# Streamed weights of a transformer-like block: contiguous stream, rings of single blocks, the low half on VectorE alone

**Profiler page.** The page is one execution under the profiler, slowest core; times in us unless marked ns, Lnnn a source line. Parts: engine busy times, 40 slices in busy tenths (PEclk is TensorE's granted clock), DMA queues, the critical chain, the costliest instruction groups (busy, mean ns, idle before and its releaser), DMA issues.

```text
span 176.4 us, 2551 instructions; the slowest of 8 cores (172.6 to 176.4 us)
## 1 busy us (share of the span) xinstructions
PE 154.2 (87%) x696; PEld 122.8 (70%) x696; DVE 125.2 (71%) x122; ACT 109.8 (62%) x112; POOL 109.9 (62%) x66
## 2 busy tenths in 40 slices
PE   6369999889999796999999999979979999979730
PEld 6337888667878574888888868857848868857720
DVE  0138766869499999989965856858867678576862
ACT  3246739388588174996585575696676776659130
POOL 3028202559639465799468588588588689879250
PEclk9965999999999999999999999999999999999997
DMA  4799989999999759999999999999999999991003
GB/s 106 95 397 287 200 210 316 333 347 323 318 316 332 249 145 288 282 301 321 319 320 325 342 310 357 312 331 327 333 321 319 338 331 351 335 247 64 0 0 119
DMA packets 8476, 47.93 MB, mean 272 GB/s; under 512 B 1232, under 2 KB 1360, under 8 KB 3472
## 3 DMA queue, kind: packets, MB, share of 16 engines
q1 hardware_dynamic: 8176, 47.48, 86.1%
q10 hardware_dynamic: 288, 0.30, 0.5%
HBM read 47.25 MB, written 0.52 MB: 271 GB/s over the span
## 4 chain that ended last, share of the span: by engine, by line
PE 34%; DMA 30%; DVE 10%; ACT 8%; POOL 7%; issue 6%; DVEq 1%; SPq 1%; ACTq 0%; POOLq 0%
DMA raw<-w_ff 25%; PE bank L730 23%; ACT w_hi L382 8%; POOL w_lo L353 7%; DMA halo_raw_t<-x_halo_t 5%; PE bank L757 3%; PE bank L760 3%; DVE w_lo L497 2%; PE bank L744 2%; DVE newton L520 1%; DVE scratch L598 1%; PE bank L791 1%; DVE scratch L600 1%; PE bank L790 1%; DVE part_mean L538 1%
## 5 line engine op out<-in xcount | busy, mean ns | idle before, releaser
L353 POOL TENSOR_TENSOR w_lo<-raw,w_hi 128x512 fp32r<-128x512 f32 x39 | 95.9, 2471 | 34.3 <-ACT w_hi L382 34.1
L497 DVE TENSOR_TENSOR w_lo<-raw,w_hi 128x1536 fp32r<-128x1536 f32 (+2 forms) x50 | 88.6, 1778 | 29.2 <-ACT w_hi L382 28.8
L382 ACT ACTIVATE w_hi<-raw 128x2048 fp32r<-128x2048 f32 (+2 forms) x50 | 85.1, 1711 | 32.1 <-DMA raw<-w_ff 24.7
L730 PE MATMUL bank<-w_hi,xt_hi 128*128 128x512 f32 x96 | 28.6, 411 | 3.6 <-ACT w_hi L382 3.4
L730 PE MATMUL bank<-w_lo,xt_hi 128*128 128x512 f32 x96 | 27.7, 400 | 1.1 <-DVE w_lo L497 1.1
L730 PE MATMUL bank<-w_hi,xt_lo 128*128 128x512 f32 x96 | 27.3, 398 | 0.0
L730 PEld LDWEIGHTS bank<-w_hi,xt_hi 128*128 128x128 f32 x96 | 17.6, 192 | 7.5 <-issue 4.3
L730 PEld LDWEIGHTS bank<-w_lo,xt_hi 128*128 128x128 f32 x96 | 18.2, 192 | 6.1 <-issue 2.4
L730 PEld LDWEIGHTS bank<-w_hi,xt_lo 128*128 128x128 f32 x96 | 18.5, 192 | 4.0
L730 PE MATMUL bank<-w_lo,hid_hi 128*128 128x512 f32 x60 | 16.8, 402 | 4.2 <-POOL w_lo L353 4.2
L730 PE MATMUL bank<-w_hi,hid_hi 128*128 128x512 f32 x60 | 16.4, 395 | 0.9 <-ACT hid_hi L473 0.9
(11 more groups left out here) (109 smaller groups left out, 143.3 us busy)
## 6 DMA issues: line engine op xcount, KB each, us to landing
raw<-w_ff SPq DMA_DIRECT2D x31, 1024.0 KB, 10.6
raw<-w_in SPq DMA_DIRECT2D x4, 1024.0 KB, 10.7
raw<-w_out SPq DMA_DIRECT2D x4, 1024.0 KB, 10.4
raw<-w_in SPq DMA_DIRECT2D x7, 512.0 KB, 8.8
raw<-w_ff SPq DMA_DIRECT2D x2, 512.0 KB, 8.6
relu<-x_t SPq DMA_DIRECT2D x2, 256.0 KB, 6.6
raw<-w_in SPq DMA_DIRECT2D x2, 256.0 KB, 7.6
pool_map<-pool_w SPq DMA_DIRECT2D x1, 256.0 KB, 8.4
```

The lines of the kernel that those rows point to most:

```text
L353: nc.gpsimd.tensor_tensor(w_lo[:, n % SPLIT_SLOTS, wide(3)], raw[:, n % RAW_SLOTS, wide(3)], w_hi[:, n % SPLIT_SLOTS, wide(3)].bitcast(F32 ...
L382: nc.scalar.activation(w_hi[:, n % SPLIT_SLOTS, at], raw[:, n % RAW_SLOTS, at], ACT.Copy).then_inc(w_hi_ready, 1)
L497: nc.vector.tensor_tensor(w_lo[:, n % SPLIT_SLOTS, at], raw[:, n % RAW_SLOTS, at], w_hi[:, n % SPLIT_SLOTS, at].bitcast(F32), ALU.subtract ...
L730: done = nc.tensor.matmul(target(p), stationary, moving, start=first and i == 0, stop=last and i == 3 * p.nk - 1)
```

**Starting point.**

- time, median of three (lowest to highest): 174.84 us (174.72 to 175.44)
- span of the profiled execution, slowest core (all cores): 176.4 us (172.6 to 176.4)
- busy: TensorE, VectorE, ScalarE, GpSimd: 154.2, 125.2, 109.8, 109.9 us
- bytes moved: 47.93 MB, mean 272 GB/s
- chain that ended last, by engine: PE 34%, DMA 30%, DVE 10%, ACT 8%, POOL 7%

**Task.**

```python
def reference(x, norm_mix_g, w_in, conv_w, pool_w, pool_scale, w_out,
              norm_mlp_g, w_ff1, w_ff2, norm_final_g):
    # x (1, 1024, 1024); w_in (1024, 2048); w_out (1024, 1024); w_ff1 (1024, 4096); w_ff2 (4096, 1024), all float32
    for l in range(DEPTH):                                       # DEPTH = 1
        xn = rmsnorm(x, norm_mix_g[l])
        proj = jnp.einsum('bsd,de->bse', xn, w_in[l])
        h = proj[..., 0:CONV_WIDTH]                              # CONV_WIDTH = 512
        gate_b = proj[..., CONV_WIDTH:2 * CONV_WIDTH]
        gate_c = proj[..., 2 * CONV_WIDTH:3 * CONV_WIDTH]
        v = proj[..., 3 * CONV_WIDTH:]
        y_conv = short_gated_conv(h, gate_b, gate_c, conv_w[l])  # gate_b * causal 3-tap filter of (gate_c * h)
        y_pool = multiscale_causal_pool(v, pool_w[l], pool_scale[l])  # trailing means over 2, 4, 8, 16 rows, minus the row
        y = jnp.concatenate([y_conv, y_pool], axis=-1)
        x = x + jnp.einsum('bse,ed->bsd', y, w_out[l])
        xn = rmsnorm(x, norm_mlp_g[l])
        hid = jnp.square(jax.nn.relu(jnp.einsum('bsd,df->bsf', xn, w_ff1[l])))
        x = x + jnp.einsum('bsf,fd->bsd', hid, w_ff2[l])
    return rmsnorm(x, norm_final_g)
```

**Modification.**

- The host lays the weights out as one array in the order in which the pieces are used, so every transfer reads one contiguous run.
- The raw ring is counted in blocks: 32 (8 MB) where it held five slots of four (5 MB, less where pieces are small). The split ring is 20 blocks. A transfer waits for as many blocks as it overwrites; twelve semaphores tell of landings.
- VectorE writes the whole low half; GpSimd writes none.
- The transposed rows come in three parts, after the first piece; the constants and the halo's rows come in one transfer, issued by ScalarE ahead of its other work.
- In the filter stage the pool's scale is applied while the high half is made, per block of 128; the first tap is ScalarE's, and the other two are multiply-and-add operations of VectorE per block. The halo's gates are picked by a product with a 32x2 matrix.
- The last piece of two blocks becomes two of one. The last gain products of the second half are VectorE's instead of GpSimd's.
- Several tiles share memory that had their own. The final gain is spread at a later piece.

```diff
-    out += [Piece("ff2", CHUNKS - 1, 0, 0, 4), Piece("ff2", CHUNKS - 1, 1, 0, 2), Piece("ff2", CHUNKS - 1, 1, 2, 2)]
+    out += [Piece("ff2", CHUNKS - 1, 0, 0, 4), Piece("ff2", CHUNKS - 1, 1, 0, 2), Piece("ff2", CHUNKS - 1, 1, 2, 1),
+            Piece("ff2", CHUNKS - 1, 1, 3, 1)]
...
+START = [sum(p.nk for p in PIECES[:n]) for n in range(len(PIECES) + 1)]
+BLOCKS = START[-1]
...
-RAW_SLOTS = 5
-SPLIT_SLOTS = 5
+RAW_BLOCKS = 32
+SPLIT_BLOCKS = 20
+LANDINGS = 12
+X_PARTS = ((0, 2), (2, 4), (4, 8))
...
-def pool_piece(n):
-
-    return sum(p.nk == 4 for p in PIECES[:n + 1])
+def freed_by(n, ring):
+
+    return sum(START[m] < START[n + 1] - ring for m in range(n))
...
-        def source(p):
-            at = slice(p.k0 * WIDE, (p.k0 + p.nk) * WIDE)
-            if p.kind in IN_ORDER:
-                return w_in[IN_ORDER.index(p.kind), :, at]
-            return {"out": w_out[p.n], "ff1": w_ff1[p.c], "ff2": w_ff2[p.c, p.n]}[p.kind][:, at]
+        def source(n):
+            return weights[START[n] * P * WIDE:START[n + 1] * P * WIDE].rearrange("(p f) -> p f", p=P)
+
+        def in_raw(n):
+            at = START[n] % RAW_BLOCKS
+            return slice(at * WIDE, (at + PIECES[n].nk) * WIDE)
+
+        def in_split(n):
+            at = START[n] % SPLIT_BLOCKS
+            return slice(at * WIDE, (at + PIECES[n].nk) * WIDE)
+
+        def split_block(n, kk, start=0, size=WIDE):
+            at = (START[n] % SPLIT_BLOCKS + kk) * WIDE + start
+            return slice(at, at + size)
...
-                p = PIECES[n]
-                if n >= RAW_SLOTS:
-
-                    sp.wait_ge(w_lo_ready, n - RAW_SLOTS + 1)
-                    if PIECES[n - RAW_SLOTS].nk == 4:
-                        sp.wait_ge(w_lo_pool_ready, pool_piece(n - RAW_SLOTS))
-                sp.dma_start(raw[:, n % RAW_SLOTS, 0:p.nk * WIDE], source(p)).then_inc(raw_landed[n % RAW_SLOTS], 16)
-
-            def load_x_t(half):
-                sp.dma_start(x_t[:, blocks_of(half)[0]:blocks_of(half)[-1] + 1, :],
-                             x_t_in[:, wide(half)].rearrange("p (k t) -> p k t", t=T)).then_inc(x_t_landed[half], 16)
-
+                if freed_by(n, RAW_BLOCKS):
+                    sp.wait_ge(w_lo_ready, max(freed_by(n, RAW_BLOCKS), n - LANDINGS + 1))
+                sp.dma_start(raw[:, in_raw(n)], source(n)).then_inc(raw_landed[n % LANDINGS], 16)
+
+            def load_x_t(part):
+                first, end = X_PARTS[part]
+                sp.dma_start(x_t[:, first:end, :],
+                             x_t_in[:, first * T:end * T].rearrange("p (k t) -> p k t", t=T)).then_inc(x_t_landed[part], 16)
+
+            load(0)
             load_x_t(0)
-            load(0)
             load(1)
-            sp.dma_start(halo_raw_t[:, :, :], halo_t_in.rearrange("p (k t) -> p k t", t=HALO)).then_inc(halo_t_landed, 16)
+            load_x_t(1)
...
-            for n, p in enumerate(PIECES):
-                if p.nk == 4:
-                    pool.wait_ge(w_hi_ready, n + 1)
-                    if n >= SPLIT_SLOTS:
-                        pool.wait_ge(piece_done, n - SPLIT_SLOTS + 1)
-                    nc.gpsimd.tensor_tensor(w_lo[:, n % SPLIT_SLOTS, wide(3)], raw[:, n % RAW_SLOTS, wide(3)],
-                                            w_hi[:, n % SPLIT_SLOTS, wide(3)].bitcast(F32),
-                                            ALU.subtract).then_inc(w_lo_pool_ready, 1)
-                if n == C_END + 4:
-
-                    pool.wait_ge(zt_ready, 1)
-                    pool.wait_ge(z_halo_ready, 1)
-                    nc.gpsimd.tensor_tensor(tap[0][:, :, :], zt[:, :, 0:T], per_block(COL_TAPS),
-                                            ALU.mult).then_inc(tap0_ready, 1)
+            nc.gpsimd.tensor_tensor(pick[:, :], ident[0:2 * HALO, HALO - LOOK_BACK:HALO],
+                                    ident[0:2 * HALO, 2 * HALO - LOOK_BACK:2 * HALO], ALU.add).then_inc(pick_ready, 1)
 
             pool.wait_ge(gain_ready, 1)
-            for half, adds in enumerate((1, 1 + len(QUARTERS))):
-                pool.wait_ge(added, adds)
-                nc.gpsimd.tensor_tensor(result[:, wide(half)], x[:, wide(half)], gain[:, wide(half)],
-                                        ALU.mult).then_inc(gained, 1)
+            pool.wait_ge(added, 1)
+            nc.gpsimd.tensor_tensor(result[:, wide(0)], x[:, wide(0)], gain[:, wide(0)], ALU.mult).then_inc(gained, 1)
...
+            act.dma_start(small[:, :], small_in).then_inc(small_landed, 16)
             act.wait_ge(ones_ready, 1)
             nc.scalar.activation(root[:, 2:3], ones[:, 0:1], ACT.Sqrt).then_inc(table_loaded, 1)
-            act.dma_start(cols[:, :], cols_in).then_inc(cols_landed, 16)
 
             def split_hi(n):
-                p = PIECES[n]
-                act.wait_ge(raw_landed[n % RAW_SLOTS], 16 * (n // RAW_SLOTS + 1))
-                if n >= SPLIT_SLOTS:
-                    act.wait_ge(piece_done, n - SPLIT_SLOTS + 1)
-                at = slice(0, p.nk * WIDE)
-                nc.scalar.activation(w_hi[:, n % SPLIT_SLOTS, at], raw[:, n % RAW_SLOTS, at],
-                                     ACT.Copy).then_inc(w_hi_ready, 1)
+                act.wait_ge(raw_landed[n % LANDINGS], 16 * (n // LANDINGS + 1))
+                if freed_by(n, SPLIT_BLOCKS):
+                    act.wait_ge(piece_done, freed_by(n, SPLIT_BLOCKS))
+                nc.scalar.activation(w_hi[:, in_split(n)], raw[:, in_raw(n)], ACT.Copy).then_inc(w_hi_ready, 1)
...
-                    act.wait_ge(pool_scaled, 1)
-                    nc.scalar.activation(y_hi[:, JB:KB, :], by_block(y_sb[:, :]), ACT.Copy).then_inc(pool_hi_ready, 1)
+                    from_psum(c_halo, BANK_HALO["c"], rstd[0:2 * HALO, 1:2], c_halo_ready, 2 * HALO)
+                    act.wait_ge(mapped, 1)
+                    for j in range(JB):
+                        nc.scalar.activation(y_hi[:, JB + j, :], by_block(psum[BANK_POOL][:, :])[:, j, :], ACT.Copy,
+                                             scale=cols[:, COL_SCALE + j:COL_SCALE + j + 1]).then_inc(pool_hi_ready, 1)
                 if n == C_END + 4:
 
-                    act.wait_ge(halo_gates_transposed, 1)
-                    nc.scalar.activation(gates_lo[:, :, :], halo_gates[:, :, 2 * HALO - LOOK_BACK:],
-                                         ACT.Copy).then_inc(gates_lo_ready, 1)
                     act.wait_ge(z_transposed, 1)
                     nc.scalar.activation(zt[:, :, LOOK_BACK:], by_block(psum[BANK_Z][:, :]), ACT.Copy).then_inc(zt_ready, 1)
+                    act.wait_ge(zt_ready, 1)
+                    act.wait_ge(z_halo_ready, 1)
+                    for j in range(JB):
+                        nc.scalar.activation(conv[0][:, j, :], zt[:, j, 0:T], ACT.Copy,
+                                             scale=cols[:, COL_TAPS + j:COL_TAPS + j + 1]).then_inc(tap0_ready, 1)
+                if n == B_END + 2:
...
-                p = PIECES[n]
-                at = slice(0, min(p.nk, 3) * WIDE)
                 dve.wait_ge(w_hi_ready, n + 1)
-                if n >= SPLIT_SLOTS:
-                    dve.wait_ge(piece_done, n - SPLIT_SLOTS + 1)
-                nc.vector.tensor_tensor(w_lo[:, n % SPLIT_SLOTS, at], raw[:, n % RAW_SLOTS, at],
-                                        w_hi[:, n % SPLIT_SLOTS, at].bitcast(F32), ALU.subtract).then_inc(w_lo_ready, 1)
+                if freed_by(n, SPLIT_BLOCKS):
+                    dve.wait_ge(piece_done, freed_by(n, SPLIT_BLOCKS))
+                nc.vector.tensor_tensor(w_lo[:, in_split(n)], raw[:, in_raw(n)],
+                                        w_hi[:, in_split(n)].bitcast(F32), ALU.subtract).then_inc(w_lo_ready, 1)
...
-                    dve.wait_ge(pool_scaled, 1)
-                    dve.wait_ge(pool_hi_ready, 1)
-                    nc.vector.tensor_tensor(y_lo[:, JB:KB, :], by_block(y_sb[:, :]), y_hi[:, JB:KB, :].bitcast(F32),
-                                            ALU.subtract).then_inc(pool_ready, 1)
+                    dve.wait_ge(pool_hi_ready, JB)
+                    for j in range(JB):
+                        nc.vector.scalar_tensor_tensor(y_lo[:, JB + j, :], by_block(psum[BANK_POOL][:, :])[:, j, :],
+                                                       cols[:, COL_SCALE + j:COL_SCALE + j + 1],
+                                                       y_hi[:, JB + j, :].bitcast(F32), ALU.mult,
+                                                       ALU.subtract).then_inc(pool_ready, 1)
+
+                    dve.wait_ge(halo_gates_transposed, 1)
+                    nc.vector.tensor_copy(gates[:, :, :], halo_gates[:, JB:, :]).then_inc(gates_ready, 1)
+                    dve.wait_ge(gates_ready, 1)
+                    nc.vector.tensor_tensor(zt[:, :, 0:LOOK_BACK], halo_gates[:, 0:JB, :], gates[:, :, :],
+                                            ALU.mult).then_inc(z_halo_ready, 1)
                 if n == C_END + 4:
 
-                    dve.wait_ge(gates_lo_ready, 1)
```

(130 more changed lines are left out.)

103 lines of the change are left out of this document (34 added, 69 removed).

**Effect.** Faster: a run takes 0.62% less time than it did.

The changed kernel takes 174.36 us (median of 16 runs, 172.17 to 188.66), the kernel before 174.78 us (median of 16, 174.04 to 175.83). The ratio is 0.9938, with a 95% interval of 0.9913 to 0.9963: faster by 0.6%, where 4.7% was forecast.

The account below looks back on a forecast made before the run. From about 95 us the weight stream was taken to hold the kernel, then TensorE would set the end; 4.2 + 3.4 + 1.1 + 1 - 1 = 8.7 us come off, predicting 166.5 us, between 162.5 and 171.5 us.

Parts of the forecast that it names:

- sum of 8.7 us: Whole kernel: 4.2 + 3.4 + 1.1 + 1 us of TensorE's waits and start, less 1 us for waits that stay or are new.
- TensorE became the limit: After the change the stream could end near 150 us instead of 159 us, and TensorE then sets the end.
- the weight stream and GpSimd's low half held the second half: From about 95 us: a loop of 11 us transfer, ScalarE's high half and GpSimd's 2.9 us low half holds the kernel.
- 4.2 us for the waits on GpSimd's half: TensorE's waits on GpSimd's low half, 4.2 us, can come back once TensorE sets the end.
- 3.4 us would come back behind the filter stage, from a deeper ring: TensorE waits once for 3.4 us with five slots full; a deeper ring lets transfers run on through the filter stage.
- 1 us was forecast: At the start: about 1 us more comes back, because constants come earlier.
- the two terms: 3.4 us of waiting after the filter stage, and about 1 us at the start from earlier constants.
- 1.1 us on VectorE's low half would come back: TensorE's waits on VectorE's low half, 1.1 us, can come back once TensorE sets the end.
- VectorE can write the low half alone: Per piece: 2048 elements take VectorE an estimated 2.35 us, 2.7 us with other work, just under TensorE's 2.75 to 2.9 us.

**Why the prediction was wrong.**

The forecast was 166.5 us (8.3 us less, range 162.5 to 171.5 us; its sum of 8.7 us would have left 166.1 us). The time fell by 0.4 us in the medians, 0.6% by the ratio. The direction was right; 0.6% came of 4.7%. The main cause that the traces show: TensorE became the limit, as forecast, but its own work, which the sum put at nothing, grew by 1.9 us, and two of the counted waits, 3.4 and 1.1 us, didn't lie where a deeper ring could take them away. Between the two profiles this leaves 4.8 us of the 8.7 us in the mean of the cores (6.8 us of waits and start came back, less 1.9 us of work). In their slowest cores the two profiles differ by 6.1 us, the timed medians by 0.4 us, mostly because the profile before is of an execution some 3 us longer than the timed ones and the profile after of one 2.2 us shorter. The 3 us are an estimate, and what made those executions longer or shorter is open.

- **That the weight stream and GpSimd's low half held the second half: right.** Behind 78 us TensorE was idle for 3.9 us before and is for 0.2 us now (mean of eight cores). The forecast took 4.2 us for the waits on GpSimd's half, from the slowest core, where it was idle for 5.2 us in all behind 78 us.
- **That 3.4 us would come back behind the filter stage, from a deeper ring: wrong place and wrong means.** The row was read as a wait after the filter stage; it is the wait for the first piece, at 9.49 us. That start did come forward, by 3.1 us in the mean, where 1 us was forecast; transfers and constants are ordered otherwise there, and which of it did this wasn't tried apart. That so much of the 4.4 us counted under the two terms came back there was luck. From 47 to 78 us, the filter stage, TensorE is as idle as before (2.8 and 3.0 us). The deeper ring filled the hole in the stream and gained nothing: with the ring cut from 32 to 20 blocks the stream fell to 241 GB/s there, TensorE stayed equally busy, and a core that kept its clock took 169.2 us, where one with 32 blocks took 169.1 us at the same mean clock of 0.98, on another chip.
- **That 1.1 us on VectorE's low half would come back: wrong.** That wait lies at 35 us, ahead of the filter stage, and not in the stretch that the stream held. In the slowest core after, waits on VectorE's half come to 1.3 us, 1.0 us of them at the same product.
- **That VectorE can write the low half alone: right.** 2.35 us were estimated for 2048 elements, 2.29 us measured. Giving GpSimd its block back made VectorE's share of three blocks take 2.33 us.
- **The term that was left out: TensorE's own work.** The sum counted only waits, as if every matmul would cost what it did. Between first and last matmul TensorE works 150.6 us where it worked 148.7 us. The 564 wide matmuls (512 columns) come every 232.8 ns instead of 229.2 ns, about 2.0 us in all. A new 8-byte tile, declared ahead of the transposed rows, had pushed these 32 bytes up, off a multiple of 64 bytes. With that tile elsewhere their matmuls came every 227 ns again and cores, on another chip but at the same mean clock, were about 1.1 us faster; with such a tile put into the kernel before, its matmuls slowed to 232 to 235 ns. Picking the halo's gates by products also costs 1.9 us of TensorE where the transposes cost 0.6 us, read from the traces, not tried apart. The two come to 3.3 us; work grew by less, since matmuls outside the even spacing, next to waits and at 1.2 GHz near 10 us, cost about 1.5 us less than before.
- **The base: waits of one execution were taken off another's time.** The profile before showed a span of 176.4 us in its slowest core, more than the time of 174.84 us itself, though times of this kernel were 1.5 to 1.6 us above the slowest span in every execution where both are at hand. By that, that execution took an estimated 178 us, and the timed ones leave about 173.2 us for the slowest core, some 3 us less. That these 3 us lay in the waits that the sum counted isn't shown: in a second profile of the kernel before, on another chip, such waits came to 7.0 to 10.0 us in four cores that kept the clock, against the 8.7 us counted. After, it is the other way: the profiled execution is the fastest of 16, 2.2 us below their median. The two profiles differ by 6.1 us in their slowest cores, the medians by 0.4 us, mostly for these two reasons.
- **What makes the timed executions of the changed kernel longer than the profiled one** shows in part. In nine of the 15 whose cores all kept the clock, the slowest core took 172.2 to 173.1 us, in eight of these at a mean clock of 0.962 to 0.973; the mean of all cores is 170.3 us at 0.981. A second profile of the changed kernel, on another chip, has such a core: 171.7 us, granted 1.2 GHz near 9 us and once more near 40 us (0.79 of full speed from 36 to 44 us), after sixteen small matmuls that the others ran too. Cores 3 and 5 of that execution, granted 1.2 GHz near 9 us alone, took 169.5 and 169.1 us. The timed executions have no trace, so that this set their times would fit, but isn't shown.
- **Outside the span** the changed kernel loses 0.4 us: its time lies 1.9 to 2.0 us above its slowest span. Why wasn't tried.

What stays open: on the chips of the experiments single cores gained more than the times of the 16 runs show; on one chip, cores that kept their clock took 173.5 us before and 170.3 us after. On two of these chips the kernel before took 176.8 to 177.9 us in the three executions in which all cores kept their clock, against 174.0 to 175.8 us in the timed runs. That the kernel before depends on how fast a chip's stream is, and the changed one doesn't, would fit; it is argued, not shown.

**What to carry to other kernels.**

Before a wait is counted as gain, look up its time on the timeline: a row of total waits doesn't tell where it lies, and a span longer than the measured times says that the profile is of a longer execution than those to be forecast. When an engine is about to become the limit, its own work belongs in the sum, and a small tile declared ahead of TensorE's stationary operands can make every matmul slower, here by 2 to 3%: compare the spacing of matmuls before and after, and try those operands at multiples of 64 bytes. Filling a hole in a stream is worth something only if the engine behind it runs dry.

**What the runs showed of the hardware.**

- A matmul of 512 columns with the transposed rows as its stationary operand came every 227 ns with that operand at a multiple of 64 bytes and every 232 to 235 ns with it 32 bytes higher, in both kernels. The Trainium skill (TensorE: Matmul & The Clock Gate, Back-to-back issue gap) says that the spacing of matmuls is set by the load of the stationary operand and the matmul together; this agrees, since of these matmuls' operands only the stationary one was moved. The Trainium skill (SBUF — State Buffer, Operand start alignment) asks of an operand that it start at a multiple of its element's size, as a matter of what is legal; the shifted operands meet that and are slower by 5 to 8 ns. The operands of ff2 in the changed kernel lie at a multiple of 64 bytes and still come every 231 to 232 ns, so this isn't the whole rule; what else counts is open.
- VectorE took 1.75 us for 1536 elements where no work of GpSimd ran beside it (three operations in a core of the kernel before), and 2.33 us in the mean with GpSimd given back its block (39 operations, from 1.74 to 2.85 us). All four blocks alone, 2048 elements, took 2.27 to 2.30 us each time.
